# Bidirectional hybrid encoder on 8 cores: the trailing gate slabs of the input projection placed behind all convolved slabs

### What is the reference?

```
def even_mixer(x, w_in, ssd_conv_w, ssd_conv_b, ...):
    z, xbc, dt_raw, qkv, gate, a_raw, b_raw = split_cols(x @ w_in, EVEN_SPLITS)
    xbc = silu(centred_depthwise_conv(xbc, ssd_conv_w) + ssd_conv_b)      # xs, B, C
    ...  # SSD scan; y * silu(z); rms_norm
    qkv = silu(centred_depthwise_conv(qkv, gdn_conv_w))                   # q, k, v
    q, k = l2_normalize(q) * GDN_HEAD_DIM ** -0.5, l2_normalize(k)
    ...  # gated delta scan in both directions
    y_b_grp = rms_norm(o, gdn_norm_w) * silu(gate)
    return concatenate([y_a, y_b_grp], axis=-1) @ w_out
# then DeepNorm, an MLP, a windowed attention layer and another MLP
```

### Which lines change?

The order of the slabs changes: the eight tiles of `v` come first, one behind the other, and then the four `gate` tiles; before, each `v` slab was followed by a `gate` slab. The host packs the weights in the same order. The turns of the last three convolved tiles are issued behind the products of the first, second and third of the trailing gate tiles, and ScalarE's copies and stores of these turns follow in the same places; the SiLU of the last convolved tile comes behind the evacuation of the first trailing gate tile. The number of matmuls, transposes, activations and stores stays.

```diff
 IN_SLABS = ([(n, s * SLAB) for s in range(4) for n in ("xs", "z")] + [("B", 0), ("C", 0)]
             + [(n, s * SLAB) for s in range(4) for n in ("k", "q")]
-            + [(n, s * SLAB) for s in range(4) for n in ("v", "gate")])
+            + [(n, s * SLAB) for n in ("v", "gate") for s in range(4)])
...
+        def turns_after(t):
+
+            behind = t.m if not t.rows else M + t.n - turns[M - 1].n - 1
+            if behind < LAG or t.rows and t.n < turns[M - 1].n:
+                return []
+            return turns[behind - LAG:behind - LAG + 1]
...
 # TensorE
                     if t.n == 2:
                         narrow_turns()
-                    if not t.rows and t.m >= LAG:
-                        turn(turns[t.m - LAG])
-                for m in range(M - LAG, M):
-                    turn(turns[m])
+                    for u in turns_after(t):
+                        turn(u)
...
 # ScalarE
-                    if not t.rows:
-                        if t.m >= 1:
-                            gate(turns[t.m - 1])
-                        if t.m >= LAG:
-                            rows_out(turns[t.m - LAG])
-                gate(turns[M - 1])
-                for m in range(M - LAG, M):
-                    rows_out(turns[m])
+                    if not t.rows and t.m >= 1:
+                        gate(turns[t.m - 1])
+                    if t.n == turns[M - 1].n + 1:
+                        gate(turns[M - 1])
+                    for u in turns_after(t):
+                        rows_out(u)
```

### What did one profiled run look like?

The page is one execution under the profiler, slowest core; times in us unless marked ns, Lnnn a source line. Parts: engine busy times, 40 slices in busy tenths (PEclk is TensorE's granted clock), DMA queues, the critical chain, the costliest instruction groups (busy, mean ns, idle before and its releaser), DMA issues. The chain is left out here.

```text
span 1621.9 us, 19968 instructions; the slowest of 8 cores (1600.7 to 1621.9 us)
## 1 busy us (share of the span) xinstructions
PE 1382.7 (85%) x7674; PEld 1181.5 (73%) x7674; DVE 718.9 (44%) x1535; ACT 612.9 (38%) x1237; POOL 408.5 (25%) x366
## 2 busy tenths in 40 slices
PE   6999988999998587437889986769999998887997
PEld 6999988989998255326778875658898897663443
DVE  3855656555564488453764643242222124241001
ACT  4544345544454245534633424232333332141100
POOL 0000000000000362188652005653555553100000
PEclk9999999777899789557978977989999999897999
DMA  7223434333132600661131125333333340683770
GB/s 230 89 88 88 127 110 128 92 107 114 63 101 69 218 1 1 190 213 48 34 101 57 38 90 196 108 139 107 128 130 130 109 151 1 230 263 104 259 259 13
DMA packets 89469, 191.48 MB, mean 118 GB/s; under 512 B 5016, under 2 KB 67608, under 8 KB 78240
## 3 DMA queue, kind: packets, MB, share of 16 engines
q1 hardware_dynamic: 55456, 166.49, 31.8%
q10 hardware_dynamic: 33920, 23.73, 4.4%
HBM read 164.34 MB, written 25.87 MB: 117 GB/s over the span
## 5 line engine op out<-in xcount | busy, mean ns | idle before, releaser
L645 DVE SCALAR_TENSOR_TENSOR in_cacc<-in_cbuf,in_cw,in_cacc 128x128 f32<-128x128 f32 (+1 forms) x664 | 218.3, 406 | 126.0 <-ACT in_cacc L495 124.0
L109 PE MATMUL ps<-in_xh,in_wh 128*128 128x388 f32 (+3 forms) x752 | 252.6, 338 | 15.9 <-DVE in_wl L583 13.4
L110 PE MATMUL ps<-in_xl,in_wh 128*128 128x388 f32 (+3 forms) x752 | 249.0, 333 | 0.0
L111 PE MATMUL ps<-in_xh,in_wl 128*128 128x388 f32 (+3 forms) x752 | 248.7, 333 | 0.0
L2025 POOL TENSOR_TENSOR l_wl<-l_raw,l_wh 128x2048 fp32r<-128x2048 f32 x40 | 184.8, 4622 | 154.8 <-ACT l_wh L2164 154.8
L109 PEld LDWEIGHTS ps<-in_xh,in_wh 128*128 128x128 f32 (+2 forms) x752 | 148.5, 198 | 16.9 <-DVE in_wl L583 13.4
L110 PEld LDWEIGHTS ps<-in_xl,in_wh 128*128 128x128 f32 (+2 forms) x752 | 148.7, 198 | 0.4
L111 PEld LDWEIGHTS ps<-in_xh,in_wl 128*128 128x128 f32 (+2 forms) x752 | 148.1, 197 | 0.3
L787 POOL MEMSET sd_eps<- 128x1 f32 x1 | 0.1, 98 | 527.4 <-POOLq L293 527.4
L2270 DVE TENSOR_TENSOR xown<-xown_t 128x384 f32<-128x384 f32 x32 | 46.6, 1455 | 194.6 <-ACT xown_t L2194 194.5
L2164 ACT ACTIVATE l_wh<-l_raw 128x2048 fp32r<-128x2048 f32 x40 | 76.4, 1909 | 103.7 <-PE ps L111 96.5
(11 more groups left out here) (348 smaller groups left out, 2841.0 us busy)
## 6 DMA issues: line engine op xcount, KB each, us to landing
l_raw<-arg_w SPq DMA_DIRECT2D x32, 1024.0 KB, 4.9
l_w<-arg_w SPq DMA_DIRECT2D x16, 2048.0 KB, 10.2
in_raw<-arg_w_in SPq DMA_DIRECT2D x25, 1024.0 KB, 6.8
scr<-in_tok ACTq DMA_DIRECT2D x26, 512.0 KB, 3.4
l_raw<-arg_w_out SPq DMA_DIRECT2D x8, 1024.0 KB, 7.2
gd_ed<-fall SPq DMA_DIRECT2D x8, 704.0 KB, 7.3
gd_kqt<-kt SPq DMA_DIRECT2D x16, 320.0 KB, 5.6
kt<-in_sil ACTq DMA_DIRECT2D x8, 512.0 KB, 5.7
```

Source lines behind the costliest of these rows:

```text
L109: pe.matmul(out, wh, xh, start=first, stop=False)
L110: pe.matmul(out, wh, xl, start=False, stop=False)
L111: return pe.matmul(out, wl, xh, start=False, stop=last)
L645: ins = dve.scalar_tensor_tensor(out=out, in0=src, scalar=weight(v, j), in1=out, op0=ALU.mult, op1=ALU.add)
```

### How fast was the old version?

| what | value |
|---|---|
| time, median of 3 runs | 1621.4 us (1618.28 to 1622.99) |
| the profiled execution's own time | 1623.82 us |
| its span on the slowest core (core 1) | 1621.9 us |
| spans of the eight cores | 1600.7 to 1621.9 us |
| granted TensorE clock of core 1, of full speed | 0.881 |
| TensorE busy | 1382.7 us (85%) |
| VectorE busy | 718.9 us (44%) |
| ScalarE busy | 612.9 us (38%) |
| GpSimd busy | 408.5 us (25%) |

### What happened to the run time?

Faster: a run takes 0.56% less time than it did.

| | before | after |
|---|---|---|
| time, median | 1621.3 us | 1613.6 us |
| ratio to before, 95% interval | | 0.9944 (0.9923 to 0.9964) |
| span of the profiled execution, slowest core | 1621.9 us | 1611.6 us |
| TensorE busy, slowest core | 1382.7 us | 1389.2 us |
| last gate evacuation to first SSD load, median of 8 cores | 13.8 us | 4.1 us |

What follows compares the result with a forecast made beforehand. The prediction took TensorE to bound the projection of v and gate; with the tail shortened and three turns adding 2.7 us to TensorE, SSD loads start 6.5 us earlier: 1621.4 - 6.5 = 1614.9 us, range 1608 to 1622.

Steps and rivals of the forecast that it cites:

- The tail: From last gate product to SSD loads: 14 us with only three turns for TensorE; turns and copies move ahead of that product.
- the same 3.9 us: End of the input projection: time from the last store's issue to the SSD phase's loads, taken as unchanged at 3.9 us.
- The price on TensorE: Trailing gate products: the moved turns lengthen TensorE's stream by 0.9 us each, 2.7 us for three.
- The order by itself costs nothing: Projection of v and gate: TensorE bounds, VectorE at 19.51 to 25.25 us of 40 has room, so the order costs nothing.
- Everything behind shifts by the same time: Phases behind the input projection: all shift by 6.5 us, since each takes its data from the phase ahead.
- The way to the other side: Projection stretch: clock staying at 0.81 instead of 1.00 costs 9.4 us, about 1624.3 us; chance of within 0.3% is 0.27.
- The sum: Whole kernel: SSD loads start at 525.0 instead of 531.53, so 6.5 us less, 1614.9 us; chance 0.66 faster by over 0.3%.

### Why was the prediction right?

The main cause: behind the last product of the input projection stood a tail, a chain of one SiLU, three turns, their copies on ScalarE and their stores, in which TensorE had nothing but these three turns to do, and the next phase doesn't load before it is done. The change put that chain between the last products. The tail from the last gate evacuation to the SSD phase's first load went from 13.8 to 4.1 us, 9.7 us less (medians of eight cores). What went into TensorE's stream instead are three turns; a gate product with a turn takes 9.37 us and one without takes 8.50 us, so they cost 3 x 0.87 = 2.6 us, and the stream from the last q tile to the last gate evacuation did grow by 2.6 us, from 133.2 to 135.9 us (medians). The difference, 7.1 us, is what the stretch from the last q tile to the first load lost on cores with the same granted clock (0.93 of full speed in 300 to 400 us, 1.00 in 400 to 500 us): 147.0 to 139.9 us.

- *The tail.* The prediction took 14.0 us before and 4.7 us after, from the rows of the slowest core. It was 13.8 and 4.1 us. The term that was sized too large is the time from the last store's issue to the loads: the prediction let the same 3.9 us pass, and on seven of eight cores it was 3.1 to 3.3 us. The last store is now that of a gate tile (384 KB), which landed 2.5 to 2.7 us behind its issue on these seven cores, and no longer that of a turn (512 KB), which took 3.2 us before (median of the stores at the end of the phase). The size of this tail also follows the number of turns in it: in a kernel that took only one turn and the SiLU out of it, it measured 9.9 us, and with one turn alone moved 10.96 us.
- *The price on TensorE.* Forecast 2.7 us, measured 2.6 us. It was rightly read from the spacing of two v tiles and not from the durations of the transposes: one transpose lasts 272 ns in the trace, and eight one after the other would be 2.2 us; but they overlap (eight in a row took 1.04 us), and the turn lengthened the stream by 0.87 us. The Trainium skill, "TensorE: Matmul & The Clock Gate", Part 4: PE-mode transpose, gives about 390 ns for a 128x128 bf16 transpose alone and about 275 ns in one kernel's context; the 272 ns of the f32 transposes here agree with the second, and 0.87 us for eight shows that this duration isn't what a transpose takes of the stream.
- *The order by itself costs nothing.* Right: with the slab order alone changed the kernel took 1.0003 of the time before (0.9969 to 1.0038), and from the last q tile to the last gate evacuation it took 133.2 us, as before. With the tail the stretch took 147.0 to 149.4 us there (147.0 before), since stores landed later on some cores. VectorE had room for v tiles one behind the other: with 30.33 us of work in 40 us TensorE stayed busy in all of them. The prediction read this room from 19.51 to 25.25 us of 40, with gate tiles between the v tiles; with the v tiles in a row the load was higher than that, but still within 40 us.
- *Everything behind shifts by the same time.* Nothing speaks against it: from the first SSD load to the end the median core took 1093.9 us before and 1094.2 us after. But single cores differ by 14 us before and 20 us after, so a loss of a few us on the slowest core would not be seen.
- *The way to the other side, a granted clock that follows the mix of tiles.* It didn't come in this result: after, all eight cores had 1.00 from 400 to 500 us. That is luck in part: in a repeat of the whole change on another chip the cores had 0.82 to 0.97 there. No link to the order was seen: of the kernel before, two cores had 0.89 and six 1.00 in one execution, and with the order alone cores were seen at 0.87 as well as at 1.00.
- *The sum.* Forecast 6.5 us, 1614.9 us. The trace accounts for 7.1 us, a ratio of 0.9956, inside the measured interval 0.9923 to 0.9964. The ratio of the total times is worth 9.1 us (5.8 to 12.5), and whether the 2 us between these are more than the spread of the runs stays open. Two causes are possible, and neither is shown. The clock over the whole kernel differed: 0.872 to 0.899 over the cores of the profiled execution before, 0.881 to 0.902 after. And where the stores land later, the old tail is longer (up to 16.2 us with the order alone), and the new one has one store in it instead of four.

A rival, that the gain came from the order or its clock, falls: at equal clocks the order alone left the stretch at 147.0 to 149.4 us and at 156.1 and 156.7 us, where it was 147.0 and 156.3 us before, and one turn moved with the order untouched took off 2.0 us.

### What carries over to other kernels?

Where a software pipeline drains at the end of a phase, look at what stands behind the last work of the busiest engine: each stage that waits there is paid in full, though ahead of it an engine may have room for it, as ScalarE had here. Put the items that need the fewest stages last, and drain the long pipeline between their products; the bill is what the drained work costs the busy engine, read from the spacing of equal tiles with and without it. And compare cores at equal granted clock over the stretch that the change touches before setting one slowest core against another.

### What did the runs show of the hardware?

Cores of one execution of the same kernel were granted different clocks over the same work: 0.93 and 1.00 on six cores before, 0.77 and 0.89 on the other two, for which the stretch took 156.3 instead of 147.0 us. These 9.3 us are more than the change gives. The two were neighbours (cores 0 and 1), and in a profile with the slab order alone changed, too, each pair of neighbours had nearly one level (0.90 and 0.90, 0.87 and 0.87, 1.00 and 1.00, 0.97 and 0.97 in 400 to 500 us); no order or placing of the work tried here was tied to it.

Stores of 512 KB from ScalarE's queue landed 3.2 us after their issue in one run and 4.3 us in another, of the same code in this part; there the third turn's copy waited 1.79 us for its buffer, where before it waited 0.64 us. The late landings came by neighbours: in that execution the medians were 4.2 to 4.4 us on cores 2, 3, 6 and 7, and 3.2 to 3.4 us on the other four. Cores 2 and 3, and 6 and 7, had reached their last gate evacuation within 0.1 us of each other, counted from each core's own start; the other pairs lay 0.6 and 3.6 us apart. That the stores of neighbours hinder each other is thus possible, but no run tests it, and why they landed later isn't settled. The Trainium skill, "DMA: Bandwidth & Descriptors", Latency and other measured facts, states that the access latency of HBM rises from 0.2 us on average to 2 us at high load; that the rise here was such a load no run shows.
